# Hybrid encoder trunk: the conv stage's two B chunks, their five taps moved from TensorE to DVE

### What is the reference?

```
xbc = u[..., SSD_WIDTH:SSD_WIDTH + SSD_XBC]
xbc = jax.nn.silu(_dwconv_centred(xbc, conv_w, conv_b)).astype(jnp.float32)
xs = xbc[..., :SSD_WIDTH].reshape(b, L, SSD_HEADS, SSD_HEAD_DIM)
...
```

### What does the change do?

What it does, in both layers:

- The convolution of B0 and B1 leaves PE. `cv_taps` makes it on DVE: per piece of 512 tokens one `tensor_scalar` (tap 0) and four `scalar_tensor_tensor` (taps 1 to 4, each adding to `S.acc[i]`), in f32, all operands in SBUF, the tap weight as a scalar of each partition. Two pieces go by turns, so a tap waits for the instruction before the last one. The calls stand at T = 0 and 1 (B0) and at T = 11 and 19 (B1), and the first taps of B1 wait until ACT has evaluated B0's piece, as both use `S.acc`.
- ACT evaluates B0 at T = 12 and B1 at T = 24, four pieces at a time, from `S.acc`.
- The transposes and their copies move from T = 15 to T = 32, and the first state step now waits for the copies.
- B0 and B1 have `S.pre` buffers of their own (2 and 3), and their diagonals are dropped.
- The halo counts go to the semaphore `q_one`, whose other waits are renumbered.

The core of the diff (the renumbered waits on `q_one` in other stages and the declarations are left out):

```diff
@@ place
-    S.pre = [A.alloc([128, L + 4], BF16) for _ in range(2)]
+    S.pre = [A.alloc([128, L + 4], BF16) for _ in range(4)]
+    S.acc = [A.alloc([128, 512], F32) for _ in range(4)]
@@ tables
+BT_AT = 32
+BT_UNIT, BT_OUT = 4, 2
+NUO = NUN - 2
 def conv_unit(n):
-    return n if n < 2 else n + 1
+    return (0, 2, 1, 3)[n] if n < 4 else n + 1
+def out_unit(n):
+    return n - 2 if n < 4 else n - 1
+def pre_buf(S, n):
+    return S.pre[n + 2 if n < 2 else n % 2]
@@ cv_pool
-    for b in range(2):
-        e.memset(S.pre[b][:, 0:2], 0.0).then_inc(c.c_halo, 1)
-        e.memset(S.pre[b][:, L + 2:L + 4], 0.0).then_inc(c.c_halo, 1)
+    for b in (2, 3, 0, 1):
+        e.memset(S.pre[b][:, 0:2], 0.0).then_inc(c.q_one, 1)
+        e.memset(S.pre[b][:, L + 2:L + 4], 0.0).then_inc(c.q_one, 1)
@@ cv_state_pe
+    if P == 0 and k == 0:
+        e.wait_ge(c.c_ev, 4 * (l * NUN + BT_UNIT + 1))
@@ cv_pe
-        elif n < NCH and s >= 4:
+        elif 2 <= n < NCH and s >= 4:
             cv_conv(c, e, l, n, s - 4, T)
...
-        if T == 15:
-            U = l * NUN + 2
+        if T == BT_AT:
             for i in range(4):
-                e.wait_ge(c.c_ev, 4 * (U - 1) + i + 1)
+                e.wait_ge(c.c_ev, 4 * (l * NUN + conv_unit(3)) + i + 1)
@@ cv_out
+        if kind == "B":
+            e.wait_ge(c.c_tap, 8 * l + 4 * n + i + 1)
...
-        e.activation(out=dst[:, i * 512:(i + 1) * 512], in_=bank, func=AF.Silu, bias=S.cwT[:, ci, 5:6], scale=1.0).then_inc(c.c_ev, 1)
+        e.activation(out=dst[:, i * 512:(i + 1) * 512], in_=S.acc[i] if kind == "B" else bank, func=AF.Silu, bias=S.cwT[:, ci, 5:6], scale=1.0).then_inc(c.c_ev, 1)
@@ cv_act
-        elif n < NCH and CONV[n][0] != "x":
+        elif n < NCH and CONV[n][0] == "C":
             cv_out(c, e, l, n, s - 4)
-        if T == 15:
...
+        if T in (12, 24):
             for i in range(4):
-                e.wait_ge(c.c_out, 4 * U + i + 1)
+                cv_out(c, e, l, T // 12 - 1, i)
+        if T == BT_AT:
+            for i in range(4):
...
+def cv_taps(c, e, l, n, i0):
+    S = c.S
+    pre, w = pre_buf(S, n), S.cwT[:, CONV[n][2], :]
+    first = c.n_dve
+    if n == 0 and i0 == 0:
+        e.wait_ge(c.q_one, 12 * l + 8)
+    for k in range(5):
+        for i in (i0, i0 + 1):
+            x = pre[:, i * 512 + k:i * 512 + k + 512]
+            if k == 0:
+                e.wait_ge(c.c_pre, 4 * (l * NCH + n) + min(i + 2, 4))
+                if n == 1:
+                    e.wait_ge(c.c_ev, 4 * l * NUN + i + 1)
+                t = e.tensor_scalar(out=S.acc[i], in0=x, scalar1=w[:, 0:1], scalar2=None, op0=ALU.mult)
+            else:
+                e.wait_ge(c.dve_step, first + 2 * (k - 1) + i - i0 + 1)
+                t = e.scalar_tensor_tensor(out=S.acc[i], in0=x, scalar=w[:, k:k + 1], in1=S.acc[i], op0=ALU.mult, op1=ALU.add)
+            if k < 4:
+                t.then_inc(c.dve_step, 1)
+                c.n_dve += 1
+            else:
+                t.then_inc(c.c_tap, 1)
@@ cv_dve
-    cv_dg(c, e, l, 0)
     for T in range(NSLOT):
         n, s = T // 8, T % 8
+        if T in (0, 1, 11, 19):
+            cv_taps(c, e, l, (0, 0, 1, 1)[(0, 1, 11, 19).index(T)], 2 * (T % 2 if T < 2 else T // 19))
...
-            if s == 0:
+            if s == 0 and n >= 2:
                 cv_dg(c, e, l, n)
```

More of the change, by code:

```diff
@@ L364, in signals @@
     c.p_par, c.p_mm, c.p_dve, c.p_act, c.p_cs, c.p_wt = [sem("p_" + n) for n in ("par", "mm", "dve", "act", "cs", "wt")]
-    c.c_halo, c.c_dg, c.c_use, c.c_pre, c.c_out, c.c_ev = [sem("c_" + n) for n in ("halo", "dg", "use", "pre", "out", "ev")]
-    c.c_bias = sem("c_bias")
+    c.c_dg, c.c_use, c.c_pre, c.c_out, c.c_ev = [sem("c_" + n) for n in ("dg", "use", "pre", "out", "ev")]
+    c.c_bias, c.c_tap = sem("c_bias"), sem("c_tap")
     c.c_xst = [sem("c_xst%d" % b) for b in range(3)]
@@ L822, in attn_V @@
         e.wait_ge(c.q_g, (2 * l + 1) * NT)
-        e.wait_ge(c.q_one, 4 * l + 1)
+        e.wait_ge(c.q_one, 12 * l + 1)
     for a in range(8):
@@ L987, in na_S @@
     if hh >= 1 and i == 0:
-        e.wait_ge(c.q_one, 4 * (l + 1))
+        e.wait_ge(c.q_one, 12 * l + 4)
         e.wait_ge(c.n_q, 16 * (7 * l + hh))
@@ L1517, in cv_conv @@
     kind, g, ci = CONV[n]
-    b, U, bank = n % 2, l * NUN + conv_unit(n), c.bank(OUT[i])
+    b, bank = n % 2, c.bank(OUT[i])
     if i == 0:
-        if n == 0:
-            e.wait_ge(c.c_halo, 4 * (l + 1))
+        if n == 2:
+            e.wait_ge(c.q_one, 12 * (l + 1))
         e.wait_ge(c.c_pre, 4 * (l * NCH + n + 1))
-        e.wait_ge(c.c_dg, l * NCH + n + 1)
-    if U > l * NUN:
-        e.wait_ge(c.c_ev, 4 * (U - 1) + i + 1)
-    if kind in "BC":
+        e.wait_ge(c.c_dg, l * (NCH - 2) + n - 1)
+    if n >= 3:
+        e.wait_ge(c.c_ev, 4 * (l * NUN + (BT_UNIT if n == 4 else conv_unit(n - 1))) + i + 1)
+    if kind == "C":
         for k in range(5):
@@ L1606, in cv_pre @@
     S = c.S
-    if tb == 0 and n >= 2:
-        e.wait_ge(c.c_out, 4 * (l * NUN + conv_unit(n - 2) + 1))
+    if tb == 0 and n >= 4:
+        e.wait_ge(c.c_out, 4 * (l * NUO + out_unit(n - 2) + 1))
     e.wait_ge(c.c_use, 4 * (l * NCH + n) + tb + 1)
-    e.activation(out=S.pre[n % 2][:, 2 + tb * 512:2 + (tb + 1) * 512], in_=c.bank(tb % 2), func=AF.Copy).then_inc(c.c_pre, 1)
+    e.activation(out=pre_buf(S, n)[:, 2 + tb * 512:2 + (tb + 1) * 512], in_=c.bank(tb % 2), func=AF.Copy).then_inc(c.c_pre, 1)
 def cv_out(c, e, l, n, i):
@@ L1692, in cv_dg @@
 def cv_dg(c, e, l, n):
-    if n >= 2:
-        e.wait_ge(c.c_out, 4 * (l * NUN + conv_unit(n - 2) + 1))
+    if n >= 4:
+        e.wait_ge(c.c_out, 4 * (l * NUO + out_unit(n - 2) + 1))
     e.tensor_tensor(out=c.S.dg[n % 2], in0=bc(c.identf.unsqueeze(1), [128, 5, 128]),
@@ L1721, in cv_bias @@
 def cv_bias(c, e, l, n, i):
-    U, ci = l * NUN + conv_unit(n), CONV[n][2]
+    ci = CONV[n][2]
     bank = c.bank(OUT[i]).rearrange("p (j c) -> p j c", c=128)
@@ L1725, in cv_bias @@
         e.wait_ge(c.w_sn, 32 + 32 * (l + 1))
-    e.wait_ge(c.c_out, 4 * U + i + 1)
+    e.wait_ge(c.c_out, 4 * (l * NUO + out_unit(n)) + i + 1)
     e.tensor_tensor(out=bank, in0=bank, in1=bc(c.S.cbx[:, ci * 128:(ci + 1) * 128].unsqueeze(1), [128, 4, 128]), op=ALU.add).then_inc(c.c_bias, 1)
+def cv_taps(c, e, l, n, i0):
[18 more added lines that the diff above has]
+                c.n_dve += 1
+            else:
+                t.then_inc(c.c_tap, 1)
 def cv_dve(c, e, l):
     S = c.S
-    cv_dg(c, e, l, 0)
     for T in range(NSLOT):
         n, s = T // 8, T % 8
+        if T in (0, 1, 11, 19):
+            cv_taps(c, e, l, (0, 0, 1, 1)[(0, 1, 11, 19).index(T)], 2 * (T % 2 if T < 2 else T // 19))
         if step_at(T) and step_at(T)[1] < NST - 1:
@@ L2247, in program_pool @@
             if i == 1:
-                e.wait_ge(c.q_one, 4 * l + 3)
+                e.wait_ge(c.q_one, 12 * l + 3)
             e.memset(c.Qz[i][(1 - i) * 64:(2 - i) * 64, :], 0.0).then_inc(c.q_one, 1)
```

6 lines of the change are left out of this document (2 added, 4 removed).

### What did one profiled run look like?

The page is one execution under the profiler, slowest core; times in us unless marked ns, Lnnn a source line. Parts: engine busy times, 40 slices in busy tenths (PEclk is TensorE's granted clock), DMA queues, the critical chain, the costliest instruction groups (busy, mean ns, idle before and its releaser), DMA issues.

```text
span 2224.1 us, 51141 instructions; the slowest of 8 cores (2201.6 to 2224.1 us)
## 1 busy us (share of the span) xinstructions
PE 1971.3 (89%) x16372; PEld 1095.9 (49%) x16372; DVE 1344.0 (60%) x2090; ACT 1500.1 (67%) x2266; POOL 926.7 (42%) x915
## 2 busy tenths in 40 slices
PE   2998999989988999599879989998998889985998
PEld 0455666545555565244434456664455555652443
DVE  2674454536789256688836644544567881666885
ACT  1568999746688567567633499996557875774663
POOL 2793110145412165377836711101453122644774
PEclk9999999989999999599999999999999999996999
DMA  9115000010654676596650050001007547755874
GB/s 188 49 39 79 11 9 11 11 30 4 129 166 138 130 171 173 163 266 224 201 119 1 1 82 11 9 11 37 1 7 155 160 132 135 185 150 174 265 258 152
DMA packets 199591, 235.75 MB, mean 106 GB/s; under 512 B 43036, under 2 KB 152604, under 8 KB 197288
## 3 DMA queue, kind: packets, MB, share of 16 engines
q1 hardware_dynamic: 148808, 199.84, 28.7%
q0 software_dynamic: 50528, 32.64, 11.5%
HBM read 185.65 MB, written 75.76 MB: 118 GB/s over the span
## 4 chain that ended last, share of the span: by engine, by line
PE 66%; DVE 9%; issue 8%; ACT 8%; DMA 7%; POOL 1%; DVEq 0%; ACTq 0%; SPq 0%; POOLq 0%; another core or an unknown queue 0%; PEldq 0%; PEld 0%
PE psall L528 17%; PE psall L828 11%; PE psall L1511 7%; PE psall L811 7%; PE psall L1892 5%; DMA arena<-w_in 4%; PE psall L1537 3%; PE psall L1022 2%; DVE arena L2016 2%; ACT arena L869 2%; ACT arena L1112 2%; PE psall L996 2%; DMA arena<-na_tab 2%; PE psall L1556 2%; PE psall L1530 2%
## 5 line engine op out<-in xcount | busy, mean ns | idle before, releaser
L528 PE MATMUL psall<-arena 128*128 128x512 bf16 x2048 | 472.0, 390 | 57.9 <-DMA arena<-w_in 37.0
L869 ACT ACTIVATE arena<-psall 128x1024 bf16<-128x1024 f32 x512 | 476.9, 1052 | 16.2 <-PE psall L811 15.0
L528 PEld LDWEIGHTS psall<-arena 128*128 128x128 bf16 x2048 | 200.6, 100 | 301.7 <-issue 85.9
L828 PE MATMUL psall<-arena 128*128 128x129 bf16 x4096 | 333.5, 223 | 10.1 <-DVE arena L900 5.5
L828 PEld LDWEIGHTS psall<-arena 128*128 128x128 bf16 x4096 | 236.4, 98 | 136.7 <-issue 132.2
L1892 PE MATMUL psall<-arena 128*128 128x512 bf16 x1024 | 244.8, 384 | 25.7 <-DVE arena L1984 22.9
L1140 DVE TENSOR_TENSOR arena<-arena 128x640 bf16<-128x640 f32 (+1 forms) x256 | 198.7, 811 | 34.9 <-ACT arena L1112 31.7
L811 PE MATMUL psall<-arena 64*128 64x512 bf16 x1024 | 201.6, 386 | 12.8 <-ACT arena L869 9.6
L879 POOL TENSOR_SCALAR arena<-arena 128x4 f32<-128x4 f32 x32 | 15.7, 489 | 449.4 <-DVE arena L918 449.4
L727 POOL TENSOR_TENSOR arena<-arena 128x16 f32<-128x16 f32 x64 | 191.5, 2992 | 10.1 <-POOL arena L724 1.1
L1462 POOL TENSOR_TENSOR arena<-arena 128x512 bf16<-128x512 f32 x128 | 134.1, 1076 | 128.3 <-ACT arena L1628 97.1
(11 more groups left out here) (197 smaller groups left out, 3536.3 us busy)
## 6 DMA issues: line engine op xcount, KB each, us to landing
arena<-x SPq DMA_DIRECT2D x48, 512.0 KB, 5.9
arena<-na_tab SPq DMA_DIRECT2D x16, 1344.0 KB, 8.4
arena<-w_in POOLq DMA_DIRECT2D x20, 1024.0 KB, 20.7
sz_d<-arena SPq DMA_DIRECT2D x64, 256.0 KB, 2.6
xs_d<-arena SPq DMA_DIRECT2D x64, 256.0 KB, 3.3
arena<-xs_d SPq DMA_DIRECT2D x32, 512.0 KB, 4.7
arena<-s_d SPq DMA_DIRECT2D x64, 256.0 KB, 5.2
arena<-sz_d SPq DMA_DIRECT2D x32, 512.0 KB, 6.1
```

What stands on the lines that cost most here:

```text
L528: t = e.matmul(out, c.hdnT[:, k, tt * 128:(tt + 1) * 128], w, start=(k == 0), stop=(k == 7))
L828: t = e.matmul(c.bank(4 + bk)[:, off:off + 129], D.Pt[i % 3][:, a * 128:(a + 1) * 128], D.V[:, kt, h, :], start=(kt == 0 and off == 0), st ...
L869: e.activation(out=D.Pt[i % 3], in_=c.psall[:, (i % 2) * 1024:(i % 2 + 1) * 1024], func=AF.Exp).then_inc(c.a_P, 1)
```

### How fast was the old version?

| | us |
|---|---|
| median of 3 runs | 2227.51 (2226.81 to 2228.54) |
| the profiled execution, its own time | 2225.63 |
| its span, slowest core (5 of 0 to 7) | 2224.1 (the other cores 2201.6 to 2221.2) |
| PE busy | 1971.3, 89% of the span |
| ACT busy | 1500.1, 67% |
| DVE busy | 1344.0, 60% |
| POOL busy | 926.7, 42% |
| chain that ended last, by engine | PE 66%, DVE 9%, issue 8%, ACT 8%, DMA 7% |
| PE L1511 on that chain | 7%, the projections of the conv stage |
| PE L1537 and L1530 on it | 3% and 2%, the convolution's matmuls |

### What was expected?

PE's instructions were taken to bound the changed stretch; removing 8.66 us per layer less waits of 1.7, 2.6, 1.1 and 0.35 gains 2.9, 5.8 for both layers. Forecast 2221.8 us against the 2227.5 median, range 2218.0 to 2228.3.

### Faster or slower?

Run time stayed within half a per cent, down by 0.17%.

Before and after were timed in turn on one chip, 22 runs of each. The medians are 2227.48 and 2224.29 us, and the ratio after/before is **0.9983, interval [0.9976, 0.9991]**: 3.8 us faster, between 2.0 and 5.3. The medians are over all runs; the ratio leaves out those in which a die ran at a lower granted clock. The gain is a little under the 0.2% from which the prediction spoke of "faster". The forecast was 5.7 us.

A forecast was written before the change was run, and what follows sets the result against it.

The forecast's parts named there:

- the 0.2% from which the prediction spoke of "faster": Whole kernel: 0.2% is 4.5 us, so times under 2223.0 us count as faster (0.55); same 0.38, slower 0.07.
- waits of 1.7, 2.6, 1.1 and 0.35 us: PE per layer: behind B0's SiLU, x0's bias behind B1's taps, B1's SiLU, and the copies of the moved transposes.
- the step: DVE, B's taps: starts of successive taps 1 to 4 lie 0.65 us apart, bounds 0.60 and 0.85.
- rival 2: DVE: taps run at the pace of dependent instructions, step 0.85 us, so no change, 2228 us; chance 0.15.
- their 0.79 against 0.60: DVE in the earlier trace: start spacing in us when an instruction waits for the last one, against the one before the last.
- Rival 3: DVE, B1's taps ahead of x0's bias: SBUF reads slow a third of the taps, step about 1.0, 2233 us; chance 0.06.
- the 8 and 14 of the prediction: PE's waits in the changed stretch, both layers: under 8 or over 14 us would show the prediction wrong.
- The later part: Stage beyond 792 us: PE is busy there, so time gained ahead stays gained; taking back or adding would refute.
- The likeliest case: Whole kernel: the main forecast, 2.9 us gained per layer, 2221.8 us; chance 0.56.
- rival 1: PE behind its longest new wait: granted clock falls to 0.50, costing 0.6 to 1.7 us per layer, about 2224; chance 0.18.
- the work around my wait is dense: PE around the 2.6 us wait: argument against a falling clock, as the earlier fall came in a string of small matmuls.
- 8.66 - 1.7 - 2.6 - 1.1 - 0.35 = 2.9: Gain per layer in us: PE's two removed convolutions of B less the four expected waits of PE.

The follow-up runs named there:

- e2: Changed kernel with the second call of B1's taps behind x0's bias (slot 27, not 19) and B1's SiLU at 28; ratio to before 0.9954.
- e1: Changed kernel with accumulators of their own for B1's taps, so they don't wait for B0's SiLU; ratio to before 0.9937.
- e11: Changed kernel with own accumulators for B1 and the SiLU of B0 and B1 one behind each copy, on e10's chip; ratio to before 0.9916.
- e4: Changed kernel with B1's taps 1 to 4 left out, accumulators still shared; ratio to before 0.9938.
- e10: Repeat of e1 (changed kernel, own accumulators for B1) on the same chip as e11; ratio to before 0.9940.
- e9: Changed kernel with B1's own accumulators, both SiLU groups spread, SiLU table loaded at T = 1, weights pieces one slot later; ratio to before 0.9947.
- e6: Kernel before with only the transposes and their copies moved to slot 32, taps staying on PE; ratio to before 1.0000.
- e8: Changed kernel with one single-column SiLU on ACT behind slot 1, to load the table early; ratio to before 0.9968.
- e3: Changed kernel with B0's four SiLU one each behind slots 9 to 12 instead of all behind 12; ratio to before 0.9943.
- e7: Changed kernel repeated without any change, on another run's chip; ratio to before 0.9979, 4.7 us faster.

### Why was the prediction partly right?

**The parts that held.** On core 2 PE ran unbroken for 24.3 us up to the first wait. Where the prediction had waits of 1.7, 2.6, 1.1 and 0.35 us, core 2 shows 1.74, 2.71, 1.04 and 0.51, for the releasers named. The call of the taps took 6.10 us (forecast 6.0), one tap 744 ns (740), the step 0.66 (0.65): rival 2 was not what happened. The Trainium skill, "VectorE: DVE Perf Modes", The DRAIN you can't avoid, has a semaphore in a chain cost nothing extra. By that rule, the trace agrees for these taps, each of which waits for the one before the last; for a wait on the last one keep their 0.79 against 0.60. Rival 3's place was rightly judged as well: POOL was idle beside B1's taps, and only when e2 pushed them beside POOL's products did three of the eight taps of a call take twice their time, so the mean step became 0.96 ((781.09 - 773.42) / 8), about the 1.0 that rival 3 had for a third of the taps. PE's waits in that stretch, both layers together, were 2 x 5.30 = 10.6 us, between the 8 and 14 of the prediction. The later part nearly kept what the first gave: from the first step to the last G it took 110.62 us, in before 110.32.

**Which case it was.** The likeliest case had the clock whole. It fell in 12 of 16 passages, and in 10 of 16 when repeated, so **rival 1** is what happened, whose time was 2224; the median is 2224.29. The step that failed is the weighing in rival 1, "the work around my wait is dense": dense work around it did not keep the clock. With it the likeliest outcome missed too: by the prediction's own line at 0.2% the result is "same", which had 0.38, and not "faster", which had 0.55. The price of the fall was within the range that the prediction gave, 0.6 to 1.7 us per layer: 56.82 - 56.13 = 0.69 us. That rival 1's time fits so closely is partly luck, since the next miss adds to it and the one in the sum takes off again.

**The sizes of the waits** are the second step that missed. With the clock whole the sum "8.66 - 1.7 - 2.6 - 1.1 - 0.35 = 2.9" should have been 2.1. PE's idle marks begin at the modelled end of its last matmul. Counted from where the next block could have started by PE's pace of 1.73 us, the four waits of core 2 are 1.89, 2.87, 1.20 and 0.68 (for the first: 731.70 + 14 x 1.727 = 755.88, against 757.77). They sum to 6.64, and 8.66 - 6.64 = 2.02, against 2.10 measured. I had sized each wait 0.1 to 0.3 us too short: four SiLU read from SBUF take 2.56 us and not 2.4, four biases 2.49 and not 2.4, and the copy of the first wait ended 0.1 us later than I had it (25.93 us into the stage, not 25.82), with PE's next block another 0.14 behind it.

**The sum.** Per passage: 2.1 us, less 0.69 in 12 of 16 passages, gives 1.58; some 0.5 of it is lost on the way to the next stage (1.58, 1.28 at the last G, 1.10 at the next stage), which the prediction did not have. About 0.2 of that are waits of PE for DVE's decay of the state, 5.19 us a passage against 4.96 in before, up to the last convolution. Two layers then make 2.2 to 3.2 us, and the runs show 3.8 (2.0 to 5.3) and 4.7 (2.4 to 6.9). In e1 two layers make 10.3 by the next stage and the runs 14.0, in e11 12.9 and 18.7. In after and all eleven runs the kernel's gain lies above that of the two stages, in e1 to e4 and e11 by more than the interval allows. It is no matter of the slowest core alone, as the mean of the core spans gives 11.9 us in e1 and 16.6 in e11. Where the rest comes from is open; the stage times are those of one execution each.

**Where the removed 17.3 us went.** Of the 8.66 us a layer 2.10 were gained with the clock whole. The wait for the accumulators took 3.5 (56.13 down to 52.66 in e1), the SiLU in a block 1.7 (52.61 in e10 down to 50.95 in e11), the table load 0.4 to 0.5 (down to 50.47 in e9, which also shifts the weights pieces), and 0.9 is left against 58.23 - 8.66 = 49.57, of which the moved transposes cost 0.44 (e6). These shares hold in this order only: taken out of after alone, the table load was worth 1.4 (the wait of 1.74 down to 0.31 in e8), as it then stands in front of a block. What was taken off PE was real; it was handed back by the order of the work on DVE and ACT. The fallen clock took 0.5 more in the mean, and in e1, with no wait over 1.75 us, it did not fall.

**What I overlooked.** The first weights piece on ACT now stands 14.56 us into the stage instead of 17.02, while its load lands between 12.2 and 16.3 us (11.7 to 15.5 in before, where ACT never waited for it). In after ACT waits for it in 7 of 16 passages, and once, core 7, layer 0, PE waits for ACT as well, by 0.32 us; in e1 that cost 1.25 us once. In e3 and e8 the third piece cost PE 2.26 and 2.33 us in one passage each. ACT, core 7, after:

```profile
756.11 0.72 ACT L1671 ACTIVATE arena<-arena 128x512 bf16<-128x512 f32 x1 [1.73 <-DMA arena<-w_out]
```

### What carries over to other kernels?

When work leaves the engine that bounds a stretch, price the chain that takes it over before counting the time: here two calls of 6 us each on an idle engine cost 4 us only because their output buffer was shared and their place in the list was ahead of a short instruction that others waited for, and one more buffer (e1) made the gain nearly four times as large (14.0 against 3.8 us). Work in one block on a shared engine (four SiLU and a table load) delays everything queued behind it by the block's length; put one piece behind each copy, and the load of the table where the next engine has slack. Before moving vector work with two SBUF inputs to another place, look at what POOL does there.

### What did the hardware show?

- **The length of a wait did not alone decide the clock.** Behind waits of 2.71 us (one of them 2.49) the mean granted clock of the next 3 us was 0.50 to 0.70 in 12 of 16 passages (after) and 10 of 16 (e7), in e8 in 5 of the 14 with such a wait, and 1.00 in the others. In layer 0 of after it stayed whole on core 2 behind 2.71 and fell on core 7 behind 2.49. It never fell behind 1.74 or 1.75, fell once behind 2.26 (e3) and once did not behind 2.33 (e8). What else decides was not tried.
- **Two engines at SBUF cost both**, as e2 showed: a tap lasts 1.53 us instead of 0.74, tap 0 1.27 instead of 0.48, a product of POOL 1.49 beside a tap and 1.22 beside tap 0 instead of 1.04.
